# The first FFN sublayer reads its input by quarters of the features

**Profiler page.** The page is one execution under the profiler, slowest core; times in us unless marked ns, Lnnn a source line. Parts: engine busy times, 40 slices in busy tenths (PEclk is TensorE's granted clock), DMA queues, the critical chain, the costliest instruction groups (busy, mean ns, idle before and its releaser), DMA issues.

```text
span 2392.5 us, 30501 instructions
## 1 busy us (share of the span) xinstructions
PE 2167.0 (91%) x12416; PEld 1774.9 (74%) x12416; DVE 1374.5 (57%) x1986; ACT 1000.2 (42%) x1567; POOL 266.3 (11%) x298
## 2 busy tenths in 40 slices
PE   3999978997999999968999988889899988897999
PEld 1777767875778777746777867667799876776997
DVE  2654657846555654645655555656576455556773
ACT  2344344333443444435444424334455334343552
POOL 0000100002100200021110021321000112310000
PEclk8999989988999999989999999999899988998999
DMA  9677483324875876564565553234565552344664
GB/s 306 194 240 244 125 212 106 125 97 150 264 263 177 272 240 232 178 217 132 162 202 187 204 130 110 79 106 160 149 185 186 161 144 63 106 150 123 186 187 139
DMA packets 374492, 412.13 MB, mean 172 GB/s; under 512 B 27511, under 2 KB 319563, under 8 KB 374352
## 3 DMA queue, kind: packets, MB, share of 16 engines
q1 hardware_dynamic: 367216, 388.37, 51.8%
q0 software_dynamic: 7136, 21.81, 2.9%
HBM read 407.49 MB, written 2.62 MB: 171 GB/s over the span
## 4 chain that ended last, share of the span: by engine, by line
PE 73%; DVE 8%; issue 4%; POOL 4%; ACT 4%; DMA 4%; SPq 2%; POOLq 0%; DVEq 0%; ACTq 0%
PE ps L169 70%; PE ps L172 3%; POOL arena L178 3%; SPq L220 2%; DVE arena L178 2%; DVE wlo L178 1%; ACT whi L175 1%; DVE arena L190 1%; ACT arena L175 1%; DMA raw<-in_ffn_w_up 1%; DMA arena<-in_mod_w 1%; POOL small L178 1%; DVE tmp L178 1%; DVE tmp L190 1%; DMA raw<-in_w_up 1%
## 5 line engine op out<-in xcount | busy, mean ns | idle before, releaser
L178 DVE TENSOR_TENSOR wlo<-raw,whi 128x1024 fp32r<-128x1024 f32 (+1 forms) x592 | 720.9, 1238 | 462.8 <-ACT whi L175 460.5
L175 ACT ACTIVATE whi<-raw 128x1024 fp32r<-128x1024 f32 (+1 forms) x592 | 607.7, 1049 | 346.0 <-DMA raw<-in_w_up 81.8
L169 PE MATMUL ps<-whi,uh 128*128 128x512 f32 (+1 forms) x1298 | 538.0, 415 | 57.8 <-DVE wlo L178 19.4
L169 PE MATMUL ps<-wlo,uh 128*128 128x512 f32 (+1 forms) x1298 | 516.6, 398 | 0.0
L169 PE MATMUL ps<-whi,ul 128*128 128x512 f32 (+1 forms) x1298 | 415.6, 397 | 0.0
L169 PE MATMUL ps<-whi,arena_r 128*128 128x512 f32 x1184 | 371.7, 392 | 2.5 <-DVE arena_r L178 2.5
L169 PEld LDWEIGHTS ps<-whi,uh 128*128 128x128 f32 x1298 | 250.6, 193 | 144.7 <-issue 43.0
L169 PE MATMUL ps<-uh,whi 128*128 128x256 f32 x984 | 284.7, 289 | 16.7 <-DVE arena L190 13.0
L169 PEld LDWEIGHTS ps<-whi,ul 128*128 128x128 f32 x1298 | 248.7, 192 | 58.4
L169 PEld LDWEIGHTS ps<-wlo,uh 128*128 128x128 f32 x1298 | 251.6, 194 | 51.2
L169 PE MATMUL ps<-ul,whi 128*128 128x256 f32 x984 | 280.5, 285 | 0.0
(11 more groups left out here) (209 smaller groups left out, 1844.4 us busy)
## 6 DMA issues: line engine op xcount, KB each, us to landing
arena<-in_mod_w SPq DMA_DIRECT2D x60, 1024.0 KB, 6.1
raw<-in_w_in SPq DMA_DIRECT2D x90, 512.0 KB, 3.6
raw<-in_ffn_w_gate SPq DMA_DIRECT2D x176, 256.0 KB, 3.9
raw<-in_ffn_w_up SPq DMA_DIRECT2D x176, 256.0 KB, 4.7
raw<-in_ffn_w_down SPq DMA_DIRECT2D x88, 512.0 KB, 3.4
raw<-in_w_up SPq DMA_DIRECT2D x88, 512.0 KB, 3.8
raw<-in_w_down SPq DMA_DIRECT2D x44, 512.0 KB, 3.5
raw<-in_hyb_w_in SPq DMA_DIRECT2D x32, 512.0 KB, 3.9
```

The costliest lines, as they stand in the source:

```text
L169: return Nothing() if self.raw is None else self.raw.matmul(out, l, r, start=start, stop=stop)
L175: return Nothing() if self.raw is None else self.raw.activation(out, src, func, **kw)
L178: return Nothing() if self.raw is None else self.raw.tensor_tensor(out, a, b, op)
```

**Old kernel.**

| what | value |
|---|---|
| median of 3 runs | 2403.63 us |
| the profiled execution: its time, and its span | 2394.31 us, 2392.5 us |
| TensorE matmul (PE) busy | 2167.0 us, 91% of the span |
| VectorE (DVE) busy | 1374.5 us, 57% |
| ScalarE (ACT) busy | 1000.2 us, 42% |
| chain that ended last, share of PE | 73% |
| DMA, 20 to 30 us and 30 to 40 us | 348 and 372 GB/s |

**Computes.**

```python
cs = jax.nn.silu(c)
mod = (cs @ mod_w[layer] + mod_b[layer]).reshape(bsz, N_SUB, 3, D_MODEL)
x = adaln_sublayer(x, mod[:, 0], lambda u: 0.5 * swiglu(u, w_gate, w_up, w_down), ln_g, ln_b)

def swiglu(u, w_gate, w_up, w_down):
    return (jax.nn.silu(u @ w_gate) * (u @ w_up)) @ w_down

def adaln_sublayer(x, m, f, ln_g, ln_b):
    shift, scale, gate = m[:, None, 0], m[:, None, 1], m[:, None, 2]
    y = f(x * (1 + scale) + shift)
    return layer_norm(DEEPNORM_ALPHA * x + (1 + gate) * y, ln_g, ln_b)
```

**Modification.**

- The eight pieces of `mod_w` are loaded and used in pairs (shift and scale of one quarter, 256 features). x comes behind the first pair; behind each later pair come three units, each with a quarter of the feature rows of one chunk.
- u is made, transposed and split by quarters, for all 256 tokens at once.
- The six blocks of the first three chunks stand open in six PSUM banks; each quarter adds 6 matmuls to each of them. The remaining 16 blocks run as before, and the turns of the first six are made two at a time beside the blocks that follow.
- The positions work of VectorE goes to the front of its program, and keeps the cosine's angle in a place of its own, so that it no longer waits for the sine.
- The second bias is loaded to a place of its own at the start.

The core of the diff; `Course` holds the order of the blocks, banks, turns and units, for the first FFN (n = 0) as below, for the others as it was:

```diff
+            self.first = o = 2 * OPEN          # OPEN = 3
+            self.order = [(c, t) for c in range(NC) for t in range(T)]
+            self.turns = [()] * o + [(2 * j, 2 * j + 1) for j in range(5)] + [(j - 1,) for j in range(o + 5, last)]
+            self.silu = [()] * (o - 1) + [(0, 1)] + [(2 * j, 2 * j + 1) for j in range(1, 5)] + [(j,) for j in range(o + 4, last)]
+            self.units = [0] * (o - 1) + [4, 4] + [2] * (last - o - 1)
+            self.loads = [0] * o + [0, 4] * (NC - OPEN)
+            self.mods = (8, 10, 12, 14, 15, 17, 18, 20)
+            self.bank = [4, 5, 0, 1, 2, 3] + [(4, 5, 0, 1)[j % 4] for j in range(last - o)]
...
+def pe_open(pe, M):
+    for q in range(5):
+        if q < 4:
+            bank = fill(pe, M, 7, ("mod_ms", 4 + q))
+            pe.wait_ge(*pe.on("csb"))
+            for part in range(2):
+                gi = 4 * part + q
+                pe.wait_ge(*pe.on(f"mod{gi}", gi))
+                for k in range(KD):
+                    j = 32 * (k % 4)
+                    last = pe.matmul(bank[j:j + 32, 256 * part:256 * part + 256], M.csb[:, k, :],
+                                     mod_set(M, gi)[1][:, k, :], k < 4, k >= 4)
+                last.then_inc(*pe.ev("mod_mv", gi))
+        for c in range(OPEN):
+            if q:
+                pe_open_chunk(pe, M, c, q - 1)
+            if q < 4 and c == 0:
+                bank = fill(pe, M, 7, ("mod_fix", 4 + q))
+                pe.wait_ge(*pe.on("mod_ms", 4 + q))
+                pe.matmul(bank, M.c("rows4"), both_sums(M), True, True).then_inc(*pe.ev("mod_sum", 4 + q))
+            if q < 4 and c == 1:
+                bank = fill(pe, M, 6, ("u_lo", -1, q))
+                pe.wait_ge(*pe.on("ln_v", "u", -1, q))
+                u = open_u(M, q)
+                for k in range(2):
+                    for t in range(T):
+                        at = k * S + t * P
+                        last = tr(pe, M, bank[:, at:at + P], u[:, t, k * P:(k + 1) * P])
+                last.then_inc(*pe.ev("u_tr", -1, q))
+
+def pe_open_chunk(pe, M, c, q):
+    rows = slice(2 * q, 2 * q + 2)
...
+    for t in range(T):
+        b = course(0).bank[2 * c + t]
+        out = M.bank(b) if q else fill(pe, M, b, ("h", 0, 2 * c + t))
...
+        for i in range(2):
+            pe.matmul(out, M.uT.hi[:, 2 * q + i, toks], v.hi[:, i, :], q == 0 and i == 0, False)
+            pe.matmul(out, M.uT.hi[:, 2 * q + i, toks], v.lo[:, i, :], False, False)
+        pe.wait_ge(*pe.on("u_lo", -1, q))
+        for i in range(2):
+            last = pe.matmul(out, M.uT.lo[:, 2 * q + i, toks], v.hi[:, i, :], False, q == 3 and i == 1)
...
+def dve_open(dve, M):
+    dve.wait_ge(*dve.on("ld_x"))
+    for q in range(5):
+        if q:
+            dve_unit(dve, M, OPEN - 1)
+        if q < 4:
...
+            dve.tt(u, M.x[:, :, sl], both(M.mb[:, 1, sl]), ALU.mult).then_inc(*dve.step("ln_v"))
+            dve.wait_ge(*dve.prev("ln_v"))
+            dve.tt(u, u, both(M.mb[:, 0, sl]), ALU.add).then_inc(*dve.ev("ln_v", "u", -1, q))
+        if q:
+            dve_unit(dve, M, 1)
...
+def sp_open(sp, M):
+    for q in range(5):
+        if q < 4:
+            sp_mod(sp, M, q)
+            sp_mod(sp, M, 4 + q)
+        if q == 0:
+            sp.dma(M.x[:, :, :], M.A["x"].rearrange("b (t p) d -> p (b t) d", p=P)).then_inc(*sp.dv("ld_x"))
+        else:
+            sp_units(sp, M, OPEN)
+    sp_units(sp, M, 8)
+
+def pool_open(pool, M):
+    pool_positions(pool, M)
+    pool_bias(pool, M, 0)
+    pool.dma(open_bias(M, 1), M.A["mod_b"][0, D:2 * D].partition_broadcast(P)).then_inc(*pool.dv("ld_modb1"))
+    pool_bias(pool, M, 2)
...
 def dve_program(dve, M):
     dve_setup(dve, M)
-    dve.todo = stage_groups(-1)
-    for i in range(9):
-        dve_mod(dve, M)
-        if i:
-            dve_mod_fix(dve, M, START_BANKS[i % 2] + 1)
+    dve_positions(dve, M)
+    dve_open(dve, M)
     dve.todo = stage_groups(0)
-    dve_adaln_in(dve, M)
-    dve_positions(dve, M)
...
 def sp_program(sp, M):
     sp_setup(sp, M)
-    sp_mods_open(sp, M, -1)
-    sp.dma(M.x[:, :, :], M.A["x"].rearrange("b (t p) d -> p (b t) d", p=P)).then_inc(*sp.dv("ld_x"))
-    sp_units(sp, M, NUNIT)
+    sp_open(sp, M)
     sp_mods_open(sp, M, 0)
```

More of the change, by code:

```diff
@@ L238, in __init__ @@
         self.mb = sb("mb", [P, 3, D])
-        modrel = sb("modrel", [P, 2 * D])
+        self.modrel = modrel = sb("modrel", [P, 2 * D])
         self.modb = modrel[:, 0:D]
@@ L467, in pe_block @@
     for h in range(2):
-        pe.wait_ge(*pe.on("u_hi", n, t, h))
+        if n >= 0:
+            pe.wait_ge(*pe.on("u_hi", n, t, h))
         for k in range(4 * h, 4 * h + 4):
@@ L473, in pe_block @@
             pe.matmul(out, M.uT.hi[:, k, toks], v.lo, False, False)
-        pe.wait_ge(*pe.on("u_lo", n, t, h))
+        if n >= 0:
+            pe.wait_ge(*pe.on("u_lo", n, t, h))
         for k in range(4 * h, 4 * h + 4):
@@ L683, in positions_views @@
                 colf=M.col("colf", T), cc=M.col("cc", T), ci=M.small[:, 504:504 + T].bitcast(I32),
-                ang=room[:, 0:32], k=room[:, 64:96], r=room[:, 128:160], ki=room[:, 192:224].bitcast(I32),
+                ang=room[:, 0:32], k=room[:, 64:96], r=room[:, 128:160], r2=room[:, 160:192], ki=room[:, 192:224].bitcast(I32),
                 f=room[:, 256:288])
@@ L725, in dve_positions @@
         dve.stt(r, k, -c, v["ang"] if c == c1 else r, ALU.mult, ALU.add).then_inc(*dve.step(q))
[L726 to L729, removed]
+    dve.wait_ge(*dve.prev(q))
+    dve.ts(v["r2"], r, math.pi / 2, None, ALU.add).then_inc(*dve.step(q))
+    for made, r in (("angle", r), ("shifted", v["r2"])):
         for op, by in ((ALU.is_gt, -1.0), (ALU.is_lt, 1.0)):
@@ L743, in act_positions @@
     act.wait_ge(*act.on("positions", "shifted"))
-    act.activation(M.cos, v["r"], ACT.Sin).then_inc(*act.ev("sine", "cos"))
+    act.activation(M.cos, v["r2"], ACT.Sin).then_inc(*act.ev("sine", "cos"))
 KIND = ("ffn", "hybrid", "ffn", "ffn", "mla", "ffn")
@@ L833, in act_mod @@
         gi = act.todo.pop(0)
-        if gi >= 2:
-            act.wait_ge(*act.on("mod_sum", gi - 2))
+        act.wait_ge(*act.on("mod_sum", max(gi - 2, 7)))
         act.wait_ge(*act.on("mod_mv", gi))
@@ L880, in out_u @@
     return M.area(ARENA - D, D)
[L883 to L891, removed]
 def dve_into(dve, M, n, t, m):
@@ L897, in dve_into @@
     halves = [slice(0, 512), slice(512, 1024)]
-    if n >= 0:
-        dve.wait_ge(*(dve.on("ln_p", "mean", n) if t else dve.on(q, "bn", n, 0)))
+    dve.wait_ge(*(dve.on("ln_p", "mean", n) if t else dve.on(q, "bn", n, 0)))
     for h, sl in enumerate(halves):
@@ L902, in dve_into @@
             dve.wait_ge(*dve.on("u_tr", n, 0, h))
[L903 to L909, removed]
+        dve.stt(u[:, sl], m[:, t, sl], ws[:, t, 12:13], M.mb[:, 1, sl], ALU.subtract, ALU.mult).then_inc(
+            *dve.ev(q, "scaled", n, t, h))
+    dve.wait_ge(*dve.on("ln_p", "rs", n, t))
     for h, sl in enumerate(halves):
         dve.wait_ge(*dve.on(q, "scaled", n, t, h))
[L912 to L916, removed]
+        dve.stt(u[:, sl], u[:, sl], ws[:, t, 14:15], M.mb[:, 0, sl], ALU.mult, ALU.add).then_inc(
+            *dve.ev(q, "u", n, t, h))
 def pe_into(pe, M, n, t):
@@ L926, with __init__ @@
 NC = NF // 2
[L927 to L930, removed]
+OPEN = 3
 MOD_ROWS = (2, 5, 8, 11, 14)
 FOLD_ROW = 14
-UNITS_AFTER = [0, 0, 4] + [2] * (2 * NC - 3)
-LOADS_AFTER = [0, 0, 4, 4] + [0, 4] * (NC - 2)
+class Course:
+    def __init__(self, n):
+        last = 2 * NC
+        if n:
+            self.first = 0
+            self.order = [(0, 0), (1, 0), (0, 1), (1, 1)] + [(c, t) for c in range(2, NC) for t in range(T)]
+            self.turns = [(), (), (0,), (1, 2)] + [(j - 1,) for j in range(4, last)]
+            self.silu = [(j,) for j in range(last)]
+            self.units = [0, 0, 4] + [2] * (last - 3)
+            self.loads = [0, 0, 4, 4] + [0, 4] * (NC - 2)
+            self.mods = (4, 6, 8, 10, 12, 14, 16, 18)
+            self.bank = [(4, 5, 0, 1)[j % 4] for j in range(last)]
+            self.turn_bank = [2 if j == 2 else 6 for j in range(last)]
+        else:
[7 more added lines that the diff above has]
+            self.bank = [4, 5, 0, 1, 2, 3] + [(4, 5, 0, 1)[j % 4] for j in range(last - o)]
+            self.turn_bank = [6 if j % 2 == 0 or j > 9 else 7 if j < 4 else 2 for j in range(last)]
@@ L937, in ffn_views, with course, ffn_up @@
+COURSES = [Course(0), Course(1)]
+def course(n):
+    return COURSES[min(n, 1)]
 def ffn_views(M):
     return M.area_two(0, NF, S), [M.area(2 * NF * S + i * S, S) for i in range(2)]
+def ffn_up(M, n, c):
+    l, i, cols = n // 3, n % 3 // 2, slice(c * 256, c * 256 + 256)
+    return [M.A[x][l, i].rearrange("(k p) n -> p k n", p=P)[:, :, cols] for x in ("ffn_w_gate", "ffn_w_up")]
 def pe_ffn(pe, M, n, second_half):
-    l, i = n // 3, n % 3 // 2
-    wg = M.A["ffn_w_gate"][l, i].rearrange("(k p) n -> p k n", p=P)
@@ L944, in pe_ffn @@
```

(159 more changed lines are left out.)

**After the run.** Run time went down by 0.52%.

The changed kernel takes 2392.58 us, the median of 17 runs (2386.15 to 2397.66), against 2403.68 us for the kernel before, measured beside it (17 runs, 2392.78 to 2418.53). The ratio is 0.9948, 95% interval 0.993 to 0.9967: 8 to 17 us faster, 12.5 us at the middle. The forecast was 30 us faster.

The account below looks back on a forecast made before the run. Input stream bounds the kernel until about 56 us, then TensorE. Six blocks ending 32 us earlier, less 2 us still owed, nothing later moving, gave -30 us: 2374 us, range 2362 to 2390 us.

Parts of the forecast that it names:

- the first six blocks end 32 us earlier: Opening FFN blocks: the sixth block ends near 69 us instead of 101, a gain of 32 us.
- 2 us of work are still owed then: After the sixth block: four transposed results and one modulation product, done before by 101 us, still cost 2 us.
- nothing later moves: After the opening blocks: no later change in time, since TensorE then runs without gaps.
- TensorE starts the third quarter's products near 50 us: Opening: third-quarter products start near 50 us as units 6 to 8 land, leaving two quarters to do.
- 50 and 69 us: Opening: forecast start of TensorE's third-quarter products (near 50 us) and end of the six blocks (near 69 us).
- 16.8 + 2 = 18.8 us: Last two quarters: 2 x 36 matmuls at 0.233 us take 16.8 us, plus about 2 us for sums and turns.
- strongest rival: Opening: TensorE stays at 1.2 GHz, 144 matmuls take 61 us, gain used up, 2402 us; within 1% had chance 0.27.
- VectorE's positions work: Opening, 70 to 80 us: TensorE busy only 5.98 of 10 us behind it; the change moves matmuls ahead of it.

**Why the prediction was wrong.**

The forecast was 2374 us, 30 us less, from three terms: the first six blocks end 32 us earlier, 2 us of work are still owed then, and nothing later moves. The direction was right and the size was not: the kernel took 2392.58 us against 2403.68 us, a ratio of 0.9948 (0.993 to 0.9967).

**The step that failed: "TensorE starts the third quarter's products near 50 us."** The change makes the input u, and with it the first FFN products, by quarters of the features, and the forecast let each quarter start when its weights have landed. TensorE started the third quarter's products at 64.0 us, and this one term holds 14.0 us of the miss of 15.4 at the sixth block (84.4 us instead of 69). From one quarter's start to the next 16.6 and 16.9 us went by, and the landing of the weights set neither. ScalarE works through its program in order, and in each quarter the copy of the next modulation products stood ahead of the rounding of the weight units. TensorE makes those modulation products only behind all products of the quarter before. So units that had landed waited for TensorE to finish, and TensorE then stood idle 3.07 us for copy (0.60), high part (0.95) and low part (1.24), at the head of each of the first three quarters.

This is the main cause, and it was shown: with the units rounded before the copy, and nothing else changed, the third quarter's products began at 53.5 us, the sixth block ended at 72.3 us instead of 84.4, the down projection began 12.1 us earlier, and the kernel took 2380.82 us, a ratio of 0.9904 (0.9874 to 0.9934) to the kernel before (2399.15 us beside it).

The forecast's 50 and 69 us lie 3.5 and 3.3 us ahead of these 53.5 and 72.3. Here the weights came as forecast: ScalarE took the last two units of the third quarter on landing, at 50.2 and 51.7 us. But from 50 to 60 us TensorE was busy all the time, so now its own work set the start. From one quarter to the next 12.3 us went by (41.17 to 53.46): 36 x 0.233 = 8.4 us of FFN products, 1.9 us of modulation products, and 2.0 us for sums, transposes, wider spacing around these and one idle time of 0.27 us. For the first two quarters the forecast did not add this work up. For the two quarters left it had 16.8 + 2 = 18.8 us; with the units rounded first they took 18.9 (53.46 to 72.3).

The Trainium skill, "PSUM — Partial Sum Buffer", section "Engine vs sequencer instructions", calls ScalarE's queue a strict FIFO. The trace agrees: ScalarE stood idle for 4.36 us before the copy at 44.20 and took the first unit 0.60 us later, though with the exchange and the same loads in the same order it could take that unit at 38.2 us. The section "Roofline" of "Perfetto Trace Analysis" in the Trainium skill takes low use of both matmul and memory for a mark of latency. From 60 to 70 us this case agrees in part: DMA was at 0.19, but TensorE was still busy 6.93 of 10 us.

**The clock, the other 1.6 us at the sixth block.** The forecast named as its strongest rival that TensorE stays at 1.2 GHz between quarters, and priced it for all 144 matmuls. It came for six to eight matmuls at the head of each of the first three quarters, spaced 0.43 us instead of 0.23 behind the idle 3.07 us. In the second quarter they went from 47.15 to 50.57, 3.42 us for what takes 1.87, so 1.55 us were lost; in the third 1.63 us. That is why the two quarters left took 20.4 us and not 18.8. The granted clock was 0.83 to 0.85 in the stretches that hold these heads, and 0.50, the lower of its two levels (1.2 GHz), from 47 to 50 us. With the units rounded first it was 1.00 in each stretch from 20 to 100 us. 3.07 + 1.55 = 4.62 us is what a quarter lost, and 16.88 - 12.29 = 4.59 us is what the exchange gave back.

**The work still owed: 2 us forecast, 3.3 us measured** (16.6 us gained at the sixth block, 13.3 at the down projection). Of these, 0.99 us is a new idle time of TensorE, up to 192.67 us, behind ScalarE's SiLU (0.39) and VectorE's product (0.43) of a late block, in front of the first 12 matmuls of the down projection. Before, those 12 ran without a gap. The other 2.3 us are near the 2 that were forecast.

**"Nothing later moves": not so in the traces.** The down projection begins and ends 13.3 us earlier. But a piece of 90 matmuls behind the first sublayer took 16.50 us instead of 13.30, at a granted clock of 0.50 for most of it, and the two profiled executions end 7.2 us apart. With the units rounded before the copy the same piece took 16.48 us; with the positions work alone moved it took 13.25, and with the quarters alone 13.26. Why it slowed was not tested, and it rests on one trace each. Over all runs 12.5 us (8 to 17) are left, which can't tell 10 us from 13.

**What the forecast did not price by itself: VectorE's positions work** (values made from the positions, for later sublayers). It counted the hole that this work left in TensorE before, at 76 to 80.8 us, into the end of the sixth block, rightly, but gave it no price of its own. With the positions work moved ahead and no quarters, the down projection began 5.9 us earlier; with the quarters and the positions work behind u, 5.6 us earlier; with both, 13.3. In total time neither part alone could be told from the kernel before (ratios 0.9995, interval 0.9964 to 1.0025, and 0.9985, interval 0.9958 to 1.0012). The three starts rest on one trace each.

**What to carry to other kernels.**

When work is cut into rounds so that a stream and TensorE overlap, don't take a round's start from landing times alone: add up all of TensorE's work in it, follow each engine's program in order, and ask of each instruction what it waits for, and what that puts off for the instructions behind it. Work that only needs data from the stream belongs ahead of work that needs TensorE's last result; here that one exchange moved the start of the down projection by 12.1 us, about as much as the whole change (13.3). And where executions of one kernel differ by more than the gain (2392.78 to 2418.53 us for the kernel before), compare where a fixed piece begins in the two traces, before trusting a difference of totals; then compare a second piece further on, since a part of the gain can be lost between them.

**What the runs showed that was not expected.**

Short idle times can cost more than they last. In the changed kernel each 3.07 us of standing was followed by six to eight matmuls at half rate, up to 1.63 us more, at heads of rounds whose TensorE was otherwise busy. The price was not fixed: with the positions work put back, the same 3.07 us at the head of the first quarter was followed by 12 slow matmuls (31.44 to 36.54 us), and at the heads of the second and the third the first four or five ran at full rate before about eight slow ones. In that first quarter the record gave a granted clock of 1.00 though the matmuls were 0.43 us apart, so the spacing is the safer sign. The idle times of 0.17 to 0.27 us within a quarter, and one of 1.02 us with the units rounded first, were followed by matmuls at their full rate, 0.23 us apart from the second on.
